# An encoder trunk on eight cores: convolution products in one burst per block, weight pieces asked for one by one

## What was changed

The convolution of a block has no parts any more: all nine lags, 144 matmuls, stand behind the third chunk (blocks 0 to 5) or behind a product of z (blocks 6 and 7), and the block statistics stand behind them. On GpSimd most lists of weight pieces are paced: each piece after the first waits for a named product of TensorE before it is asked for; outside the layers with the fold products, one or two pieces per list are moved to the last list.

```diff
--- before.py
+++ after.py
@@ -34,7 +34,6 @@
 NJ = 9
 HC = 8
 GR = 4
-PART = ((0, 1, 2), (3, 4, 5), (6, 7, 8))
 HALF = S // 2
 US = S + HC
 NLAY = 4
@@ -469,31 +468,29 @@
                                   rhs=hn(g, c)[:, k, lo:], start=(k == 0), stop=(k == NQ - 1))
                 mm.then_inc(m_p, 1)
 
-            def conv(g, e, part):
+            def conv(g, e):
                 n, w = conv_no(g), e % 2
                 t, L, _ = layer(g)
                 lo = s_lo(t, L)
-                if part == 0:
-                    q.wait_ge(d_uph[w], 16 * GR * (4 * n + e // 2 + 1))
-                    if t:
-                        q.wait_ge(a_head, 8 * (n - 2) + e + 1)
-                    q.wait_ge(g_cw, 8 * n + e + 1)
-                    if e == 0:
-                        q.wait_ge(v_u, EVICT[("a", g, 1, 2)])
-                        last = SUM_NO[(t, L, 2) if L or t == 0 else (t - 1, 4, 2)]
-                        wait_read(last)
-                        wait_read(last - 1)
-                    else:
-                        q.wait_ge(v_ph, 8 * n + e)
-                for i in PART[part]:
+                q.wait_ge(d_uph[w], 16 * GR * (4 * n + e // 2 + 1))
+                if t:
+                    q.wait_ge(a_head, 8 * (n - 2) + e + 1)
+                q.wait_ge(g_cw, 8 * n + e + 1)
+                if e == 0:
+                    q.wait_ge(v_u, EVICT[("a", g, 1, 2)])
+                    last = SUM_NO[(t, L, 2) if L or t == 0 else (t - 1, 4, 2)]
+                    wait_read(last)
+                    wait_read(last - 1)
+                else:
+                    q.wait_ge(v_ph, 8 * n + e)
+                for i in range(NJ):
                     for r in range(4):
                         for c in range(4):
                             mm = q.matmul(out=ps[3 + r][32 * c:32 * c + 32, lo:S],
                                           lhsT=cw[w][32 * r:32 * r + 32, c * NJ + i, :],
                                           rhs=uph[w][32 * r:32 * r + 32, c, HC - i + lo:HC - i + S],
                                           start=(i == 0), stop=(i == NJ - 1), skip_group_check=True)
-                if part == 2:
-                    mm.then_inc(m_conv, 1)
+                mm.then_inc(m_conv, 1)
 
             def stat(g, e):
                 n = conv_no(g)
@@ -625,32 +622,21 @@
                                 spread(*key)
                         if g in (0, 2) and (e, c) in FOLD_SLOT:
                             fold(g, FOLD_SLOT.index((e, c)))
-                        if (e, c) == (2, 1):
-                            conv(g, 0, 0)
                         if (e, c) == (2, 2):
-                            conv(g, 0, 1)
-                            conv(g, 0, 2)
-                        if e >= 3:
-                            conv(g, e - 2, c)
-                        if e >= 3 and c == 1:
+                            conv(g, 0)
+                        if e >= 3 and c == 2:
+                            conv(g, e - 2)
                             stat(g, e - 3)
                     for i in range(24):
                         c, e = i // 8, i % 8
                         proj_z(g, c, e)
                         if g in (0, 2) and i == 0:
                             fold(g, 15)
-                        if i == 0:
-                            conv(g, 6, 0)
                         if i == 1:
-                            conv(g, 6, 1)
-                            conv(g, 6, 2)
+                            conv(g, 6)
                             stat(g, 5)
-                        if i == 3:
-                            conv(g, 7, 0)
                         if i == 4:
-                            conv(g, 7, 1)
-                            conv(g, 7, 2)
-                        if i == 5:
+                            conv(g, 7)
                             stat(g, 6)
                         if i == 6:
                             stat(g, 7)
@@ -1320,6 +1306,12 @@
                     piece = wps[j, i].rearrange("r k c -> r (k c)")
                 q.dma_start(out=wr[:, n % NS, :], in_=piece).then_inc(d_w[n % NS], 16)
 
+            def paced(g, keys, products):
+                for i, key in enumerate(keys):
+                    if i:
+                        q.wait_ge(m_p, PLACE[products[i - 1]] + 1)
+                    load(g, *key)
+
             def load_ab(g, e):
                 load(g, "A", e, 1)
                 load(g, "A", e, 0)
@@ -1384,7 +1376,10 @@
                     a = {e: [("A", e, 1), ("A", e, 0)] for e in range(4, NQ)}
                     z = [("Z", e) for e in range(NQ)]
                     o = [("O", e) for e in range(NQ)]
+                    blocks = {e: [("a", g, e + 1, 0), ("a", g, e + 1, 1), ("b", g, e + 1, 2)] for e in range(2, 7)}
                     if g in (0, 2):
+                        early = [("a", g, 1, 0), ("a", g, 0, 1), ("a", g, 1, 1), ("a", g, 0, 2), ("a", g, 1, 2), ("a", g, 2, 0)]
+                        third = [("a", g, 3, 0), ("b", g, 3, 1), ("a", g, 3, 1), ("b", g, 3, 2), ("a", g, 3, 2), ("b", g, 4, 0)]
                         f = [[("F", i) for i in (4 * h, 4 * h + 1, 4 * h + 2, 4 * h + 3, 8 + h)] for h in range(2)]
                         loads[2] = f[0] + a[4]
                         loads[3] = a[5] + f[1]
@@ -1394,19 +1389,17 @@
                     else:
                         loads[2] = a[4] + z[0:1]
                         loads[3] = a[5] + z[1:2]
-                        loads[4] = a[6] + z[2:4]
-                        loads[5] = a[7] + z[4:6]
-                        loads[6] = z[6:8]
+                        loads[4] = a[6] + z[2:3]
+                        loads[5] = a[7] + z[3:4]
+                        loads[6] = z[4:8]
                     for e in range(2, NQ):
                         if g in (0, 2) and e in (2, 3):
-                            for key in loads[e]:
-                                load(g, *key)
+                            paced(g, loads[e], early if e == 2 else third)
                         build(n, e)
                         if L == 0 and t:
                             store_x(t - 1, *halves[e - 2])
-                        if not (g in (0, 2) and e in (2, 3)):
-                            for key in loads[e]:
-                                load(g, *key)
+                        if e < 7 and not (g in (0, 2) and e in (2, 3)):
+                            paced(g, loads[e], blocks[e])
                     q.wait_ge(v_ph, 8 * n + 8)
                     for key in o:
                         load(g, *key)
```

## What the kernel has to compute

```python
for i in range(4):                        # x is (2, 16384, 1024) float32
    hn = rmsnorm(x, norm_g[i])
    if i % 2 == 0:                        # convolution layer
        a, b, z = split(hn @ w_in, 3)     # 1024 columns each
        u = a * sigmoid(b)
        u = causal_depthwise_conv(u, dw, width=31) + dw_b
        u = silu(layernorm(u)) * silu(z)
        y = u @ w_out
    else:                                 # pooling layer
        u, z = split(hn @ w_in, 2)        # 1024 columns each
        d = causal_window_mean(u, 2 | 4 | 8 | 16 by channel group) - u
        y = (grouped_matmul(d, w_grp) + b_grp) * scale * silu(z)
        y = y @ w_out
    x = x + y
return rmsnorm(x, final_g)
```

## Baseline

| what | value |
|---|---|
| median of 3 runs | 1817.38 us (1815.35 to 1817.58) |
| profiled execution, its own time | 1818.3 us |
| its span, slowest core (all cores 1810.0 to 1816.5) | 1816.5 us |
| TensorE matmul busy | 1774.9 us, 98% |
| VectorE, ScalarE, GpSimd busy | 62%, 44%, 25% |
| share of the last chain: TensorE, DMA, VectorE | 96%, 2%, 1% |
| TensorE's granted clock, mean | 0.996 of 2.4 GHz |
| TensorE's longest waits: for the squares of x at the start; a weight piece; the moved u of the first convolution block | 12.7, 5.1, 4.0 us |

### Its profile

The page is one execution under the profiler, slowest core; times in us unless marked ns, Lnnn a source line. Parts: engine busy times, 40 slices in busy tenths (PEclk is TensorE's granted clock), DMA queues, the critical chain, the costliest instruction groups (busy, mean ns, idle before and its releaser), DMA issues.

```text
span 1816.5 us, 45741 instructions; the slowest of 8 cores (1810.0 to 1816.5 us)
## 1 busy us (share of the span) xinstructions
PE 1774.9 (98%) x17212; PEld 897.3 (49%) x17212; DVE 1125.8 (62%) x1804; ACT 794.3 (44%) x1411; POOL 446.2 (25%) x508
## 2 busy tenths in 40 slices
PE   5999999999999999999999999999999999999997
PEld 2455545555555544454554454554444455445453
DVE  3246797534787832769642488774276964248886
ACT  5125634323675422653332466552265333236433
POOL 2133401122511032720103261102263010226000
PEclk9999999999999999999999999999999999999999
DMA  8775406387624177920517651315883051752223
GB/s 201 147 155 124 76 1 93 56 158 163 157 45 77 30 159 182 243 48 1 82 41 142 146 136 31 74 32 143 210 236 56 1 82 30 144 119 52 42 36 128
DMA packets 123094, 185.28 MB, mean 102 GB/s; under 512 B 13984, under 2 KB 73504, under 8 KB 119040
## 3 DMA queue, kind: packets, MB, share of 16 engines
q0 software_dynamic: 51888, 116.33, 34.4%
q1 hardware_dynamic: 64656, 60.77, 12.0%
q10 hardware_dynamic: 6336, 5.26, 0.9%
HBM read 208.49 MB, written 20.97 MB: 126 GB/s over the span
## 4 chain that ended last, share of the span: by engine, by line
PE 96%; DMA 2%; DVE 1%; issue 0%; SPq 0%; ACT 0%; DVEq 0%; ACTq 0%; POOLq 0%
PE ps L468 25%; PE ps L561 25%; PE ps L600 25%; PE ps L578 12%; PE ps L491 5%; PE ps L423 1%; PE ps L504 1%; PE ps L547 1%; DMA wr<-w 1%; DMA phases<-phases 1%; PE ps L443 0%; DVE x L1024 0%; DMA x<-x 0%; PE ps L535 0%; DVE slot L1024 0%
## 5 line engine op out<-in xcount | busy, mean ns | idle before, releaser
L468 PE MATMUL ps<-slot,wr 128*128 128x512 bf16 (+3 forms) x2304 | 475.0, 361 | 6.9 <-DMA wr<-w 5.1
L561 PE MATMUL ps<-slot,wr 128*128 128x512 bf16 (+4 forms) x2304 | 480.1, 357 | 0.5 <-DVE rr L1062 0.5
L468 PEld LDWEIGHTS ps<-slot,wr 128*128 128x128 bf16 x2304 | 217.8, 98 | 234.4 <-issue 31.7
L561 PEld LDWEIGHTS ps<-slot,wr 128*128 128x128 bf16 x2304 | 220.7, 98 | 219.5 <-issue 9.1
L1321 POOL DMA_DIRECT2D wr<-w x308 | 166.0, 558 | 648.2 <-PE ps L578 414.9
L1037 DVE SCALAR_TENSOR_TENSOR phases<-tmp,ps 128x512 bf16<-128x512 f32 (+2 forms) x144 | 91.6, 636 | 329.1 <-PE ps L468 258.4
L789 ACT ACTIVATE slot<-ps 128x512 bf16<-128x512 f32 (+4 forms) x288 | 158.5, 552 | 222.3 <-PE ps L561 220.8
L776 ACT ACTIVATE tmp<-ps 128x512 f32<-128x512 f32 (+2 forms) x144 | 80.2, 558 | 386.5 <-PE ps L468 369.0
L1332 POOL TENSOR_TENSOR cw<-band,prm_sb 128x1152 bf16<-128x1152 f32 x48 | 104.8, 2188 | 582.8 <-PE ps L491 581.9
L578 PE MATMUL ps<-slot,wr 128*128 128x512 bf16 (+3 forms) x1152 | 247.5, 358 | 0.0
L1218 DVE TENSOR_TENSOR x<-x,ps 128x512 f32<-128x512 f32 (+1 forms) x288 | 178.6, 626 | 106.3 <-PE ps L600 104.4
(11 more groups left out here) (82 smaller groups left out, 1340.5 us busy)
## 6 DMA issues: line engine op xcount, KB each, us to landing
wr<-w POOLq DMA_DIRECT2D x308, 256.0 KB, 8.1
wr<-wps POOLq DMA_DIRECT2D x48, 256.0 KB, 9.4
vreg<-phases SPq DMA_DIRECT2D x128, 88.0 KB, 7.1
phases<-phases SPq DMA_DIRECT2D x120, 88.0 KB
x<-x POOLq DMA_DIRECT2D x8, 1024.0 KB, 22.1
phases<-x SPq DMA_DIRECT2D x6, 1024.0 KB, 17.0
out<-x POOLq DMA_DIRECT2D x6, 1024.0 KB, 6.7
out<-x POOLq DMA_DIRECT2D x6, 768.0 KB, 5.4
```

The lines of the kernel that those rows point to most:

```text
L468: mm = q.matmul(out=o[:, lo:N[c]], lhsT=wr[:, w, k * 128:k * 128 + 128], rhs=hn(g, c)[:, k, lo:], start=(k == 0), stop=(k == NQ - 1))
L561: mm = q.matmul(out=o[:, lo:N[c]], lhsT=wr[:, w, k * 128:k * 128 + 128], rhs=hn(g, c)[:, k, lo:], start=(k == 0), stop=(k == NQ - 1))
```

## Forecast, written ahead of the run

TensorE, busy 98% of the span, was taken to bound the kernel. Fewer bursts (27 us), block 6's statistics (about 1 us) and the u wait (4.0 us) gave 32 us, with 1 us off for pacing: 1786 us, range 1780 to 1796.

## On the chip

Change in run time: +2.9%.

The kernel became slower: 1883.83 us (median of 9 runs) against 1818.72 us (median of 10 runs of the kernel before beside them); the ratio is 1.029, 95% interval 1.024 to 1.035, and is taken of the runs in which no die was held at a lower clock for long, as happens to some runs of either kernel. The forecast was 1786 us.

What follows compares the result with a forecast made beforehand.

Steps and rivals of the forecast that it cites:

- TensorE bounds the kernel, and what leaves its stream leaves the time: Whole kernel, above all convolution layers: TensorE is busy 98% of the span, its pieces almost without wait, so start-to-start distance counts.
- A split burst costs 0.35 us, 78 fewer give 27 us: Six convolution layers: 21 bursts become 8 in each, 78 fewer in all, at about 0.35 us each, saving 27 us.
- The first wait for a moved u goes: First convolution: its 4.0 us wait should go, as it comes a pair of products later beside fewer moving weight pieces.
- Paced pieces may come late: A block's second weight piece is asked for later, with some 10 us of products between; 1 us taken off.
- The strongest adverse case: Paced pieces land 3 us late in six blocks of all six layers: 108 us of waits, ending at 1893 us; chance 3%.

## Looking back

### Why the prediction was wrong

**The cause.** The change made the kernel 2.9% slower because TensorE ran out of instructions. They come in blocks of 256 (16 KB), and a matmul with its weight load is two. The nine lags of a block in one burst are 288 instructions in 1.75 us; an instruction transfer takes about 1 us, and TensorE goes on some 1.4 us behind its end. No transfer started more than about 150 matmuls ahead of its place in the stream (an estimate, as the places between the gaps are interpolated), so little more than one block lies in store. So TensorE stood still in gaps for which the profile names no releaser: 41.1 us on core 3, against 1.2 us before. On all eight cores the gaps of 0.4 us or more came to 36.6 to 48.5 us, against 0 to 1.8 us, and 187 of the 196 ended 1.2 to 1.7 us behind the end of an instruction transfer. With the same burst made of half as many, wider matmuls the gaps fell to 5.2 us and the kernel took 1783.85 us; with the convolution's columns in twice the instructions (two bursts per block) they rose to 110.3 us and the kernel took 2045.19 us, part of it added matmul time and part a lower clock (0.945). With the long burst alone, the weight loads as before, the kernel took 1874.31 us, with 23 of the changed kernel's 24 gaps ahead of the same matmuls; with the paced loads alone it took 1815.92 us.

**"TensorE bounds the kernel, and what leaves its stream leaves the time": the step that failed.** The first half is right. The sum took the cost of 144 matmuls in a row from bursts of 48 and 96 and scaled it up, as if the stream could always be fed at that rate; waits for instructions stood in it with nothing, and they came to 41.1 us on core 3. The profile of before already held the sign: on TensorE the convolution's line had waits without a releaser, few and short,

```profile
PE ps L491 <- issue: 1.5, 3, 0.6
```

and on core 3 the only large one, 0.82 us, cut a burst of 96, the longest kind there was:

```profile
709.99 1.11 PE L491 MATMUL ps<-phases,cw 32*32 32x352 bf16 x78
711.92 0.47 PE L491 MATMUL ps<-phases,cw 32*32 32x352 bf16 x18 [0.82 <-issue]
```

It ended 1.39 us behind the end of an instruction transfer, like those of the changed kernel. The Trainium skill ("Runtime: NRT & Kernel Launch", "Instruction fetch mechanics") states that instructions are refilled in 16 KiB blocks of 256 and that crossing a block's boundary is mostly hidden. The trace agrees on the size, and on the hiding while bursts were at most 96 matmuls (1.2 us of gaps); with bursts of 144 it was not hidden in 28 gaps, 41.1 us in sum, and the measurement decides.

**"A split burst costs 0.35 us, 78 fewer give 27 us": right in kind, slightly high.** It is the price of each switch between large products and small convolution matmuls. From one block's statistics to the next the kernel before takes 12.39 us (651.73 to 664.12 us on core 3), and the kernel with the long burst and thin weight pieces, in blocks without a gap, 11.77 us (648.74 to 660.51 us). That is 0.62 us for two bursts, 0.31 us each and 24 us for 78. With half the instructions per burst the kernel came 34 us below that of before; 13 us of that are its shorter bursts, and 21 us are left, or 25 us with the 4 us of gaps that it still has beyond those of before. That it measured 1783.85 us, near the forecast of 1786 us, is in part luck, as those 13 us were in no forecast.

**"The first wait for a moved u goes": right.** It was 2.3 us on core 3 and 4.0 us on the slowest core, and after the change it is on none of the eight cores. With the paced loads alone it was 1.9 us on core 3 and at most 2.8 us on any core (4.7 us before), and the kernel was 2.7 us faster. But core 3 gained nothing at its named waits in sum, 23.8 us before and 24.6 us after: the wait for the squares of x grew by 1.3 us, and one wait of 2.1 us for ScalarE is new.

**"Paced pieces may come late": no loss.** Beyond the single wait at the start (5.1 us, 4.9 us before) TensorE waited for no weight piece on core 3. The strongest adverse case was built on the wrong risk, and its 3% held all of the chance of a slower kernel.

**The sum as it came out,** core 3, before to after: gaps 41.1 - 1.2 = +39.9 us; 20 us more at half the clock (30.3 for 10.3 us), +10 us; removed switches -24 us; named waits +1 us. Together +27 us; measured +30.3 us (1810.5 to 1840.8 us). The rest fits what a gap costs at its restart: a burst with a gap of 2.17 us took 4.15 us up to the next piece instead of 1.75 us, 0.23 us more than the gap, part of which is the lower clock already counted. Core 2, which had no stretch at 0.81 either, lost 36.9 us (1815.3 to 1852.2 us), with 47 us more in gaps of 0.4 us or more and 30 us more at half the clock.

That covers the two timed runs in which no core had a clock under 0.985: 1857.06 and 1859.49 us. In three more, that of the median among them (1873.78, 1879.56 and 1883.83 us), a pair of cores stood at 0.971 to 0.975 and set the time. In the profiled execution two cores with 0.971 and 0.972 had spent 161.2 us at 0.81, which is worth 161.2 x 0.19 = 31 us. That the pairs of the timed runs lost their time in the same way is not shown, as those runs have no trace, and why the level comes is open. The slowdown does not hang on it: with the long burst alone no core of the profiled execution was at 0.81, and that execution took 1879.56 us.

### What to carry to other kernels

Count instructions per microsecond, not only columns: small matmuls side by side in the array (here about 12 ns each, two instructions) use up a block of 256 instructions in 1.6 us, while the next needs about 1 us of transfer and 1.4 us more before TensorE goes on; then merging bursts costs more than the switches that it saves. Before merging, look for "issue" waits in the longest bursts that the kernel already has; if there are any, spread such work between long matmuls, or make it of fewer and wider instructions. An engine that is 98% busy can still lose time to the supply of its instructions.

### What the runs showed that was not expected

- TensorE stopped inside bursts with no semaphore in them, up to 5.9 us long in the kernel with halved columns, at fixed places in the instruction stream: behind the 72nd and the 121st matmul of the same bursts in two kernels with different data traffic, and one, two or three instruction blocks apart where they follow each other closely.
- Data traffic lengthens these gaps: with the weight pieces cut to a sixteenth, 14.8 us instead of 41.1 us. The instruction transfers are not slower under traffic (1.0 us against 1.1 us without), they start later: those ahead of the gaps by a median of 41 matmuls.
- Each gap can cost more than itself: behind a stop of about 1.7 us the clock was at 1.2 GHz for part of the next 8 us, 1.7 us more.
- Halving the columns of a 32x32 matmul (352 to 176) does not halve its time in a burst: 1.06 us for 80 whole ones, 13.3 ns each, and 1.51 us for 160 halves, 9.4 ns each.
- A burst cut in two, with one pair of products between the halves, still left 10.6 us of gaps; 48 matmuls behind every product pair left 1.2 us.
